# The next group's row transposes ahead of the output projection in four attentions of a two-layer hybrid step on eight cores

## The chip, the cores and the metric

The kernel runs on the eight cores of one Trainium2 chip. Each core takes a share of the requests (two prompt sequences of 256 rows, and half of a 2,048-row sample whose other half it computes only as far as keys and values need it), and the cores exchange nothing while they run. The time is that of the slowest core in device microseconds; lower is better.

## The reference

Two layers of a backbone step. Each layer normalises its rows, applies a shift and a scale that come from a conditioning vector, and multiplies by one input projection into ten parts: queries, keys, values, gates and the inputs of a short convolution and of a pooling branch. The core of it:

```python
xn = _rmsnorm(x, norm_g) * (1 + scl) + shift
proj = xn @ w_in
q, k, v, z_a, h_c, b_c, c_c, z_c, u_p, z_p = jnp.split(proj, SPLIT_IDX, axis=-1)
...
attn = _attend(q, k_all, v_all) * jax.nn.silu(z_a)
conv = b_c * _short_conv(c_c * h_c, conv_w, conv_b) * jax.nn.silu(z_c)
pool = _pool_mix(u_p, pool_w, pool_scale) * jax.nn.silu(z_p)
out = jnp.concatenate([attn, conv, pool], axis=-1) @ w_out
return x + gate * out, k, v
```

Queries and keys are normalised by head and, in the sample, rotated by a two-dimensional rotary table. The width is 1,024, with 8 query heads and 2 key heads of 64. The sample attends to its 2,048 rows and 256 cached ones, 18 tiles of 128 keys.

## The kernel before

Work is cut into groups of 512 rows: `P` the prompt rows, `S` a group of sample rows that is computed in full, `K` a group for keys and values only. All five engines run through one list, `PROGRAM` (line 172). Each entry is a group that is attended, or none, and a plan: units of other work that are laid between the parts of that attention. A sample attention has 72 items (4 pairs of heads by 18 key tiles). TensorE takes them in pairs: scores for two items, values for the two before, then the plan's pieces of these two items. ScalarE computes one exponential per item (128x1024, line 950). Scores use banks 0 to 3 of the accumulation memory, values 4 and 5, and all units of a plan take banks 6 and 7 in turn, so that each unit waits until an engine has emptied the bank of the unit before the last one.

`spread` (line 144) shares the plan's units over the items by the numbers in `COST`, and `("by", 20)` is a mark: what stands ahead of it must be done by item 20, and what stands behind it is shared over the rest, up to item 71. Nothing else sets the order, and each engine does its own part of every unit in the order of the list. The units that matter here:

- `("Y", t)`: VectorE scales four tiles of rows into `ybf` (line 1002, output shown as R). It may start when the products of the group before are out of that memory (`r1_free`), the last of which is GpSimd's at line 1464.
- `("N", t, kp)`, four of them: TensorE transposes eight blocks each into one bank (line 501). ScalarE (line 829) empties the banks of units 0 and 2, VectorE (line 1017) those of 1 and 3, both into `xn`.
- `("XH", t)`, `("H", t)`: GpSimd copies the halo rows, and TensorE multiplies them (line 598). ScalarE (line 876) and VectorE (lines 1132, 1133) read the result.
- `("AT", t, 3)`: transposes of the last head pair of the attention before (line 637), copied into `mix` by VectorE (line 1217). Those of head pairs 0 to 2 follow items 21, 39 and 57 by themselves.
- `("O", t, i, nn)`, eight of them: the output projection of the group attended before (line 650). VectorE multiplies by the gate row (line 1226) and GpSimd adds to the rows (line 1471). `("F", t, i)` is the final norm, with a square on ScalarE (line 912) and a product on VectorE (line 1233).
- `("RL", t)`, `("RM", t)`: GpSimd issues the load of the rotary table (line 1409), and later multiplies the gain into it (line 1414).
- `proj_units(t)`: queries (line 565), gates (line 586), query transposes (line 577) and features (line 613) of the next group, with casts (line 1079), powers (line 1398) and gate products (line 1124).

An `N` unit waits for all four tiles of rows, then for its bank:

```python
e.wait_ge(*at("dve_yb", t, 3))
b = take((t, "n", kp), ("dve_xn" if kp % 2 else "act_xn", t, kp))
```

Of the kernel before, what the change touches and what calls it, by code (L numbers as in the profile page):

```python
# [51 lines left out]
P0, P1 = ("P", 0), ("P", 1)  # L52
K0 = [("K", 0, g) for g in (0, 1, 2, 3)]
S0 = [("S", 0, g) for g in (3, 2, 0, 1)]
K1 = [("K", 1, g) for g in (3, 2, 0, 1)]
S1 = [("S", 1, g) for g in (1, 0)]
# [22 lines left out]
def norm_units(t):  # L79
    return [("Y", t)] + [("N", t, kp) for kp in range(4)] + ([("XE", t)] if t[0] == "K" else [])  # L80
# [14 lines left out]
def halo_units(t):  # L95
    return [("XH", t), ("H", t)]


def proj_units(t, keys=()):
    u = [("Q", t, 0), ("Z", t, 0)] + ([("RM", t)] if t[0] == "S" else []) + [("Q", t, 1)] + list(keys)  # L100
    u += [("QC", t, 0), ("Z", t, 1), ("Z", t, 2), ("QC", t, 1), ("QT", t, 0), ("Q", t, 2), ("Z", t, 3), ("QT", t, 1), ("Q", t, 3)]
    u += [("QC", t, 2), ("f", t, "zp1"), ("f", t, "zp0"), ("QC", t, 3), ("QT", t, 2), ("f", t, "u1"), ("QT", t, 3)]
    u += [("f", t, x) for x in ("u0", "h0", "c0", "h1", "c1")] + [("PO", t, 1)]
    u += [("f", t, x) for x in ("zc0", "b0")] + [("PO", t, 0)] + [("f", t, x) for x in ("zc1", "b1")]
    return u


def mod_units(l, ns):
    u = []
    for n in ns:  # L110
        u += [("MA", l, n, 0), ("MA", l, n, 1)] + ([("MT", l, n - 1)] if n > ns[0] else [])
    return u + [("MT", l, ns[-1])]


def out_units(t, final=False):
    u = []
    for i in range(4):
        u += [("O", t, i, 0), ("O", t, i, 1)]
        if final and i:
            u.append(("F", t, i - 1))  # L120
    return u + ([("F", t, 3)] if final else [])


def mixed_units(out, mod):

    return out[0:2] + mod[0:2] + out[2:5] + mod[2:5] + out[5:8]
# [17 lines left out]
def spread(t, plan):  # L144
# [6 lines left out]
    while rest:  # L151
# [23 lines left out]
                                                      ("KC", P0), ("CK", 0)] + proj_units(P0, [("KT", P0)])),  # L175
    (P0, halo_units(S0[0]) + norm_units(S0[0]) + proj_units(S0[0])[0:2]),
    (None, mod_units(0, (4, 5)) + [("AT", P0, 3)] + proj_units(S0[0])[2:]),
    (S0[0], halo_units(S0[1]) + out_units(P0) + [("by", 20), ("RL", S0[1])] + norm_units(S0[1]) + proj_units(S0[1])),
    (S0[1], halo_units(S0[2]) + [("Y", S0[2]), ("AT", S0[0], 3)] + out_units(S0[0]) + [("by", 20), ("RL", S0[2])]
     + norm_units(S0[2])[1:] + proj_units(S0[2])),  # L180
    (S0[2], halo_units(S0[3]) + [("Y", S0[3]), ("AT", S0[1], 3)] + out_units(S0[1]) + [("by", 20), ("RL", S0[3])]
     + norm_units(S0[3])[1:] + proj_units(S0[3])),
    (S0[3], [("W1",), ("S", K1[0]), ("AT", S0[2], 3)] + mixed_units(out_units(S0[2]), mod_units(1, range(6))) + [("by", 20), ("RL", K1[0]), ("RL", K1[1]), ("RL", K1[2])]
     + mod_units(1, range(6))[5:] + [("by", 46)]
     + norm_units(K1[0]) + [("W3", 1), ("S", K1[1]), ("CK", 1)] + key_phase(K1[0:3], None, (K1[2],)) + [("S", P1)]),
# [2 lines left out]
        ("S", K1[3]), ("KC", P1)] + proj_units(P1, [("KT", P1)])),  # L188
    (P1, norm_units(K1[3]) + [("KV", K1[3], 0), ("KV", K1[3], 1)]),
    (None, [("RM", K1[3]), ("KC", K1[3]), ("AT", P1, 3)] + halo_units(S1[0]) + proj_units(S1[0], [("KT", K1[3])])),  # L190
    (S1[0], halo_units(S1[1]) + [("Y", S1[1])] + out_units(P1, True) + [("by", 20), ("RL", S1[1])] + norm_units(S1[1])[1:] + proj_units(S1[1])),
    (S1[1], [("AT", S1[0], 3)] + out_units(S1[0], True) + [("by", 20)]),
    (None, [("AT", S1[1], 3)] + out_units(S1[1], True)),
]
# [1574 lines left out]
```

## Time and profile before

| | |
|---|---|
| median of 3 runs | 1174.59 us (1174.24 to 1178.46) |
| the profiled execution's own time | 1183.21 us |
| its span, on core 6 (all cores 1168.2 to 1181.6) | 1181.6 us |
| TensorE busy | 876.2 us, 74% |
| ScalarE busy | 622.8 us, 53% |
| VectorE busy | 525.7 us, 44% |
| GpSimd busy | 354.1 us, 30% |

The profile is of one execution, on the slowest core. Its span is the time from the first to the last instruction, and the execution's own time is 1.6 us longer. Engines are named PE (TensorE matmul), PEld (its weight loads), DVE (VectorE), ACT (ScalarE), POOL (GpSimd). Times in rows are microseconds from the start of the span.

### The profile page before, as it was taken

How to read it: one execution, taken by the hardware profiler on the slowest of the kernel's cores; microseconds unless marked ns; L12 is line 12 of the kernel's file. 1: busy time of each engine (PE TensorE's matmuls, PEld its weight loads, DVE VectorE, ACT ScalarE, POOL GpSimd, SP SyncE). 2: the span in 40 equal slices, each digit the busy share in tenths (PEclk: the TensorE clock that was granted, in tenths of full speed). 3: DMA queues.
4: the chain of work that ended last, by engine and by line, in shares of the span. 5: the costliest groups of instructions: out<-in, count | busy, mean ns of one | idle time of the engine just before them, and what ended most of it. 6: DMA issues, size and time to landing. Idle time of an engine off the chain costs nothing.

```text
span 1181.6 us, 21125 instructions; the slowest of 8 cores (1168.2 to 1181.6 us)
## 1 busy us (share of the span) xinstructions
PE 876.2 (74%) x7892; PEld 441.7 (37%) x7996; DVE 525.7 (44%) x955; ACT 622.8 (53%) x800; POOL 354.1 (30%) x405
## 2 busy tenths in 40 slices
PE   1465865879779887988797875758657787889665
PEld 0255433334334443444342343434243343334332
DVE  0057764472365335533552122446755643553113
ACT  0156313116567576767675567634132276676881
POOL 2134520433231233123312202246314342413104
PEclk9987998789799899999998886879978997998897
DMA  8999302842200000000006648806000001000001
GB/s 209 263 259 161 99 1 63 75 60 90 46 1 1 1 10 1 2 1 10 2 2 161 191 127 129 144 1 125 1 1 0 1 25 75 1 1 37 37 2 71
DMA packets 41061, 73.51 MB, mean 62 GB/s; under 512 B 8896, under 2 KB 17344, under 8 KB 40960
## 3 DMA queue, kind: packets, MB, share of 16 engines
q1 hardware_dynamic: 27360, 52.07, 14.7%
q0 software_dynamic: 13600, 20.09, 12.1%
q8 instruction: 64, 1.05, 0.4%
q14 instruction: 37, 0.30, 0.1%
HBM read 78.85 MB, written 9.45 MB: 75 GB/s over the span
## 4 chain that ended last, share of the span: by engine, by line
PE 48%; DVE 13%; ACT 13%; issue 11%; DMA 8%; POOL 4%; SPq 2%; DVEq 1%; another core or an unknown queue 0%; ACTq 0%; POOLq 0%
PE pp L613 9%; PE pp L650 9%; PE pp L749 7%; ACT pt L950 7%; PE pp L718 7%; PE pp L565 4%; DMA wo<-w_ada 3%; PE pp L586 3%; DVE R L1002 2%; ACT xn L829 2%; PE pp L481 2%; SPq L1596 2%; PE pp L542 2%; PE pp L501 2%; PE pp L524 2%
## 5 line engine op out<-in xcount | busy, mean ns | idle before, releaser
L950 ACT ACTIVATE pt<-pp 128x1024 bf16<-128x1024 f32 x448 | 435.6, 1022 | 202.1 <-PE pp L718 182.7
L613 PE MATMUL pp<-xn,wi 128*128 128x512 bf16 x732 | 184.3, 393 | 20.9 <-DVE R L1079 6.8
L1471 POOL TENSOR_TENSOR xb<-R,xb 128x512 f32<-128x512 f32 x56 | 70.9, 1268 | 187.5 <-DVE R L1226 186.8
L749 PEld LDWEIGHTS pp<-V,pt 128*128 128x128 bf16 x2368 | 85.5, 100 | 69.8 <-issue 66.4
L613 PEld LDWEIGHTS pp<-xn,wi 128*128 128x128 bf16 x768 | 71.4, 101 | 103.5 <-issue 12.0
L749 PE MATMUL pp<-V,pt 128*128 128x65 bf16 x2368 | 104.1, 199 | 2.7 <-ACT pt L950 1.8
L1226 DVE TENSOR_TENSOR R<-pp,gbc 128x512 f32<-128x512 f32 x64 | 44.0, 690 | 116.2 <-PE pp L650 114.9
L718 PE MATMUL pp<-qg,KT 64*128 64x512 bf16 x576 | 94.7, 407 | 0.1
L501 PE MATMUL pp<-identb,R 128*128 128x128 bf16 x480 | 47.0, 273 | 49.6 <-DVE R L1002 30.2
L565 PE MATMUL pp<-wi,xn 128*128 128x512 bf16 x239 | 68.7, 421 | 18.1 <-DVE qg L1124 9.1
L1391 POOL TENSOR_SCALAR ss<-ss 128x8 f32<-128x8 f32 x42 | 13.4, 319 | 228.5 <-DVE ss L1042 228.3
L650 PE MATMUL pp<-wo,mix 128*128 128x512 bf16 x236 | 70.3, 409 | 11.1 <-DVE mix L1217 9.8
L1398 POOL TENSOR_TENSOR rs<-ss,half 128x8 f32<-128x8 f32 x42 | 72.3, 1721 | 9.0 <-POOL ss L1391 8.7
L650 PE MATMUL pp<-wo,mixf 128*128 128x512 bf16 x242 | 69.7, 402 | 1.1 <-issue 0.4
L829 ACT ACTIVATE xn<-pp,mdc,gsc_s 128x512 bf16<-128x512 bf16 x60 | 43.0, 781 | 47.1 <-PE pp L501 47.0
L1464 POOL TENSOR_TENSOR mixf<-R 128x512 bf16<-128x512 f32 (+1 forms) x16 | 18.4, 1152 | 161.9 <-DVE R L1189 161.9
L718 PE MATMUL pp<-qg,xb 64*128 64x512 bf16 x288 | 50.9, 403 | 17.2 <-ACT pt L950 16.2
L586 PE MATMUL pp<-wi,xn 128*128 128x512 bf16 x243 | 60.7, 387 | 3.9 <-DVE R L1079 1.9
L501 PEld LDWEIGHTS pp<-identb,R 128*128 128x128 bf16 x480 | 40.3, 126 | 53.3 <-issue 31.6
L481 PE MATMUL pp<-wo,scs 128*32 128x512 f32 x96 | 21.3, 981 | 46.7 <-DMA wo<-w_ada 46.7
L749 PEld LDWEIGHTS pp<-xb,pt 128*128 128x128 bf16 x1152 | 41.7, 100 | 29.0 <-issue 27.2
L749 PE MATMUL pp<-xb,pt 128*128 128x65 bf16 x1152 | 50.6, 199 | 1.4 <-ACT pt L950 1.1
(165 smaller groups left out, 1204.1 us busy)
## 6 DMA issues: line engine op xcount, KB each, us to landing
wo<-w_ada SPq DMA_DIRECT2D x48, 256.0 KB, 6.9
xb<-xs SPq DMA_DIRECT2D x4, 2048.0 KB, 20.4
wi<-w_in POOLq DMA_DIRECT2D x2, 3072.0 KB, 55.0
qg<-w_ada SPq DMA_DIRECT2D x24, 256.0 KB, 4.6
R<-w_ada SPq DMA_DIRECT2D x24, 256.0 KB, 6.3
wi<-w_in POOLq DMA_DIRECT2D x4, 1024.0 KB, 28.7
ys<-xb SPq DMA_DIRECT2D x8, 512.0 KB, 2.6
mixf<-rows POOLq DMA_DIRECT2D x13, 256.0 KB, 9.6
```

Of the source, the lines that this page charges most:

```text
L481: mm = first(e.matmul(banks[b][32 * g:32 * g + 32, :], lhsT=scs32[:, k, :], rhs=wpiece(l, k), start=(kk == 0), stop=(kk == 1), skip_group_ ...
L501: tr = first(e.transpose(bankb[b][:, kk * 512 + i * 128:kk * 512 + (i + 1) * 128], ybf[:, i, (2 * kp + kk) * 128:(2 * kp + kk + 1) * 128], ...
L565: mm = first(e.matmul(banks[b], lhsT=xn[:, k, i * 128:(i + 1) * 128], rhs=wi[:, k, QO:QO + 512], start=(k == 0), stop=(k == 7)))
L586: mm = first(e.matmul(banks[b], lhsT=xn[:, k, i * 128:(i + 1) * 128], rhs=wi[:, k, ZAO:ZAO + 512], start=(k == 0), stop=(k == 7)))
L613: mm = first(e.matmul(banks[b], lhsT=wi[:, k, FEATS[name]:FEATS[name] + 128], rhs=xn[:, k, :], start=(k == 0), stop=(k == 7)))
L650: mm = first(e.matmul(banks[b], lhsT=(mix[:, k, :] if k < 4 else feats(t, k - 4))[:, i * 128:(i + 1) * 128], rhs=wo[:, k, nn * 512:(nn + 1 ...
L718: mm = e.matmul(banks[st + ab], lhsT=KT[64 * ab:64 * ab + 64, kt * 128:(kt + 1) * 128], rhs=q[64 * ab:64 * ab + 64, j, :], start=True, sto ...
L749: mm = e.matmul(banks[4 + ab][:, 66 * i:66 * i + 65], lhsT=pt[:, idx % NPT, ab * 512 + i * 128:ab * 512 + (i + 1) * 128], rhs=V[:, vt, ab, ...
L829: s = e.activation(out=xn[:, k, :], in_=bankb[bank_of[(t, "n", kp)]][:, (k % 2) * 512:(k % 2 + 1) * 512], func=AF.Identity, scale=gsc_s[:, ...
L950: e.activation(out=pt[:, idx % NPT, :], in_=pp[:, st * 512:(st + 2) * 512], func=AF.Exp, scale=0.125)._wait_ge(*at("st", a, idx)).then_inc ...
L1398: e.tensor_tensor(out=rs[:, s, :], in0=ss[:, s, :], in1=half[:], op=ALU.pow).then_inc(*up("pool_rs", *key))
L1471: e.tensor_tensor(out=x, in0=R3[:, m % 2, :], in1=x, op=ALU.add)._wait_ge(*at("dve_om", t, i, nn)).then_inc(*up("pool_acc", t, i, nn))
```

## The change

In the plans of the attentions of `S0[0]`, `S0[1]`, `S0[2]` and `S1[0]` the units that prepare the next group's `xn` move: the scaling of the rows stands first, and the four transpose units stand ahead of the output projection, where they stood behind the mark at item 20. `norm_units(t)[1:]` is the four `N` units without their `Y`.

```diff
-    (S0[0], halo_units(S0[1]) + out_units(P0) + [("by", 20), ("RL", S0[1])] + norm_units(S0[1]) + proj_units(S0[1])),
-    (S0[1], halo_units(S0[2]) + [("Y", S0[2]), ("AT", S0[0], 3)] + out_units(S0[0]) + [("by", 20), ("RL", S0[2])]
-     + norm_units(S0[2])[1:] + proj_units(S0[2])),
...
+    (S0[0], [("Y", S0[1])] + halo_units(S0[1]) + norm_units(S0[1])[1:] + out_units(P0) + [("by", 20), ("RL", S0[1])] + proj_units(S0[1])),
+    (S0[1], [("Y", S0[2])] + halo_units(S0[2]) + [("AT", S0[0], 3)] + norm_units(S0[2])[1:] + out_units(S0[0]) + [("by", 20), ("RL", S0[2])]
+     + proj_units(S0[2])),
...
-    (S1[0], halo_units(S1[1]) + [("Y", S1[1])] + out_units(P1, True) + [("by", 20), ("RL", S1[1])] + norm_units(S1[1])[1:] + proj_units(S1[1])),
+    (S1[0], [("Y", S1[1])] + halo_units(S1[1]) + norm_units(S1[1])[1:] + out_units(P1, True) + [("by", 20), ("RL", S1[1])] + proj_units(S1[1])),
```

The plan of `S0[2]` changes as that of `S0[1]` does. The shares move too: ahead of item 20 stand 76 units of cost instead of 68 (75 instead of 67 in the first and the fourth, which have no `AT`), and behind it 166 instead of 174.

TensorE at the start of the first attention, before. Lines 718 and 749 are scores and values, 598 the halo, and 650 the output projection:

```order
L718 MATMUL pp<-qg,KT 128x512 x4
L598 MATMUL pp<-xh,wi 128x16 x48
L650 MATMUL pp<-wo,mix 128x512 x2
L718 MATMUL pp<-qg,KT 128x512 x4
L749 MATMUL pp<-V,pt 128x65 x16
L650 MATMUL pp<-wo,mix 128x512 x2
L650 MATMUL pp<-wo,mixf 128x512 x4
```

And the same place now, where line 501 is the transposes:

```order
L718 MATMUL pp<-qg,KT 128x512 x4
L598 MATMUL pp<-xh,wi 128x16 x48
L501 MATMUL pp<-identb,R 128x128 x4
L718 MATMUL pp<-qg,KT 128x512 x4
L749 MATMUL pp<-V,pt 128x65 x16
L501 MATMUL pp<-identb,R 128x128 x28
L650 MATMUL pp<-wo,mix 128x512 x2
```

The first four of the 32 transposes stand behind the halo in the first pair of items, and the others in the second pair, with the first quarter of an output unit behind them.

TensorE at the end of the output projection in the first attention, before. Line 637 is the transposes of a head pair, 565 queries, 586 gates:

```order
L650 MATMUL pp<-wo,mix 128x512 x2
L650 MATMUL pp<-wo,mixf 128x512 x4
L718 MATMUL pp<-qg,KT 128x512 x4
L749 MATMUL pp<-V,pt 128x65 x16
L501 MATMUL pp<-identb,R 128x128 x28
L637 MATMUL pp<-identb,att 128x128 x4
L718 MATMUL pp<-qg,KT 128x512 x4
L749 MATMUL pp<-V,pt 128x65 x16
L501 MATMUL pp<-identb,R 128x128 x4
L565 MATMUL pp<-wi,xn 128x512 x6
```

And now:

```order
L650 MATMUL pp<-wo,mix 128x512 x2
L650 MATMUL pp<-wo,mixf 128x512 x4
L718 MATMUL pp<-qg,KT 128x512 x4
L749 MATMUL pp<-V,pt 128x65 x16
L565 MATMUL pp<-wi,xn 128x512 x8
L637 MATMUL pp<-identb,att 128x128 x4
L718 MATMUL pp<-qg,KT 128x512 x4
L749 MATMUL pp<-V,pt 128x65 x16
L586 MATMUL pp<-wi,xn 128x512 x6
```

The first query unit follows the output projection at once. VectorE at the start of the second attention, before, from the last product of the attention ahead (line 1300):

```order
L1300 TENSOR_TENSOR att<-R,qg 128x2x4x64
L1132 TENSOR_TENSOR uh<-hhs,pp 128x32
L1133 COPY uph<-pp 128x32
L1002 TENSOR_SCALAR R<-xb,rstd 128x1024 x4
L1217 COPY mix<-pp 128x512
L1226 TENSOR_TENSOR R<-pp,gbc 128x512 x7
```

And now:

```order
L1300 TENSOR_TENSOR att<-R,qg 128x2x4x64
L1002 TENSOR_SCALAR R<-xb,rstd 128x1024 x4
L1132 TENSOR_TENSOR uh<-hhs,pp 128x32
L1133 COPY uph<-pp 128x32
L1217 COPY mix<-pp 128x512
L1017 TENSOR_SCALAR xn<-pp,gsc_s,mdc 128x512 x4
L1226 TENSOR_TENSOR R<-pp,gbc 128x512 x7
```

The rows stand ahead of the halo's reads, and both evictions of transposes ahead of the output projection's products.

## Rows read from the trace of the kernel before

**Rows 1.** The page's chain of work that ended last, shares by engine.
```profile
PE 48%; DVE 13%; ACT 13%; issue 11%; DMA 8%; POOL 4%; SPq 2%; DVEq 1%; another core or an unknown queue 0%; ACTq 0%; POOLq 0%
```

**Rows 2.** Table by stretch, the four attentions; columns in its first line.
```profile
core 6: us, PE busy (x) PEld busy (x) DVE busy (x) ACT busy (x) POOL busy (x), PEclk, DMA share, GB/s
...
sum 477.00, PE 400.76 PEld 190.55 DVE 218.70 ACT 327.52 POOL 144.53; mean PE 100.19 PEld 47.64 DVE 54.68 ACT 81.88 POOL 36.13
```

**Rows 3.** The same table for stretches of the first to fourth attention, in order.
```profile
294.90:309.03 14.13, 6.30 (x60) 4.56 (x58) 6.52 (x10) 6.19 (x8) 2.59 (x2) 0.66 0.44 94
309.03:313.05 4.02, 4.02 (x25) 1.53 (x25) 0.00 (x0) 1.09 (x2) 0.00 (x0) 0.51 0.02 4
390.50:393.29 2.79, 0.20 (x5) 0.17 (x4) 1.95 (x4) 0.88 (x1) 0.00 (x0) 0.50 0.00 0
393.29:398.25 4.96, 4.96 (x27) 1.91 (x27) 0.69 (x1) 1.17 (x2) 0.68 (x1) 0.50 0.02 3
419.40:427.57 8.17, 3.66 (x62) 2.74 (x60) 2.80 (x6) 6.06 (x8) 2.05 (x2) 1.00 0.13 34
508.10:511.86 3.76, 0.14 (x5) 0.15 (x3) 2.92 (x5) 1.31 (x2) 0.00 (x0) 0.87 0.00 0
511.86:515.73 3.87, 3.87 (x28) 1.50 (x28) 0.66 (x1) 0.61 (x1) 0.00 (x0) 0.68 0.00 0
536.87:546.28 9.41, 4.90 (x63) 3.38 (x61) 2.79 (x6) 6.16 (x8) 2.04 (x2) 0.82 0.11 28
970.34:984.41 14.07, 5.75 (x63) 3.82 (x61) 5.85 (x9) 7.80 (x10) 4.38 (x6) 0.67 0.58 206
984.41:989.08 4.67, 4.67 (x28) 1.84 (x28) 0.00 (x0) 1.74 (x2) 0.00 (x0) 0.53 0.00 0
```

**Rows 4.** TensorE's timeline, first attention: start, us, instructions, idle before and releaser.
```profile
266.82 1.36 PE L598 MATMUL pp<-xh,wi 128*128 128x16 bf16 x48 [2.05 <-POOL xh L1449]
...
299.15 1.12 PE L501 MATMUL pp<-identb,R 128*128 128x128 bf16 x10 [4.17 <-DVE R L1002]
```

**Rows 5.** Timelines of VectorE and of GpSimd, first attention.
```profile
295.12 3.89 DVE L1002 TENSOR_SCALAR R<-xb,rstd 128x1024 bf16<-128x1024 f32 x4
...
265.17 1.15 POOL L1464 TENSOR_TENSOR mixf<-R 128x512 bf16<-128x512 bf16 x1 [2.51 <-DVE R L1189]
```

**Rows 6.** VectorE's timeline, start of the second attention.
```profile
386.90 0.69 DVE L1300 TENSOR_TENSOR att<-R,qg 128x512 bf16<-128x512 f32 x1
...
389.37 2.74 DVE L1002 TENSOR_SCALAR R<-xb,rstd 128x1024 bf16<-128x1024 f32 x4 [0.20 <-issue]
```

**Rows 7.** TensorE's timeline, end of the output projection in the second attention.
```profile
419.40 1.06 PE L501 MATMUL pp<-identb,R 128*128 128x128 bf16 x16
422.13 0.84 PE L501 MATMUL pp<-identb,R 128*128 128x128 bf16 x12 [1.67 <-ACT xn L829]
424.35 0.40 PE L637 MATMUL pp<-identb,att 128*128 128x128 bf16 x4 [1.38 <-ACT xn L829]
...
425.71 0.39 PE L501 MATMUL pp<-identb,R 128*128 128x128 bf16 x4
427.57 1.24 PE L565 MATMUL pp<-wi,xn 128*128 128x512 bf16 x5 [1.47 <-DVE xn L1017]
```

**Rows 8.** Timelines of ScalarE and of VectorE, end of the fourth attention's output projection.
```profile
973.84 1.92 ACT L950 ACTIVATE pt<-pp 128x1024 bf16<-128x1024 f32 x2
...
975.82 1.28 DVE L1233 SCALAR_TENSOR_TENSOR xb<-xb,rstd 128x1024 f32<-128x1024 f32 x1 [0.83 <-POOL rstd L1378]
```

**Rows 9.** Rotary load to landing, first and second attention; GpSimd's use in the second.
```profile
mixf<-rows POOLq DMA_DIRECT2D x1, 256.0 KB, 9.5
...
mixf<-rows POOLq DMA_DIRECT2D x1, 256.0 KB, 3.3
...
435.35 1.26 POOL L1414 TENSOR_TENSOR mixf<-mixf,gtab_s 128x512 f32<-128x512 f32 x1
```

**Rows 10.** TensorE's waits behind the output projection, second attention: us, times, longest.
```profile
PE pp L565 <- DVE qg L1124: 2.3, 2, 1.9
```

More of the change, by code:

```diff
@@ L177 @@
     (None, mod_units(0, (4, 5)) + [("AT", P0, 3)] + proj_units(S0[0])[2:]),
-    (S0[0], halo_units(S0[1]) + out_units(P0) + [("by", 20), ("RL", S0[1])] + norm_units(S0[1]) + proj_units(S0[1])),
-    (S0[1], halo_units(S0[2]) + [("Y", S0[2]), ("AT", S0[0], 3)] + out_units(S0[0]) + [("by", 20), ("RL", S0[2])]
-     + norm_units(S0[2])[1:] + proj_units(S0[2])),
-    (S0[2], halo_units(S0[3]) + [("Y", S0[3]), ("AT", S0[1], 3)] + out_units(S0[1]) + [("by", 20), ("RL", S0[3])]
-     + norm_units(S0[3])[1:] + proj_units(S0[3])),
+    (S0[0], [("Y", S0[1])] + halo_units(S0[1]) + norm_units(S0[1])[1:] + out_units(P0) + [("by", 20), ("RL", S0[1])] + proj_units(S0[1])),
+    (S0[1], [("Y", S0[2])] + halo_units(S0[2]) + [("AT", S0[0], 3)] + norm_units(S0[2])[1:] + out_units(S0[0]) + [("by", 20), ("RL", S0[2])]
+     + proj_units(S0[2])),
+    (S0[2], [("Y", S0[3])] + halo_units(S0[3]) + [("AT", S0[1], 3)] + norm_units(S0[3])[1:] + out_units(S0[1]) + [("by", 20), ("RL", S0[3])]
+     + proj_units(S0[3])),
     (S0[3], [("W1",), ("S", K1[0]), ("AT", S0[2], 3)] + mixed_units(out_units(S0[2]), mod_units(1, range(6))) + [("by", 20), ("RL", K1[0]), ("RL", K1[1]), ("RL", K1[2])]
```

## The prediction

> **What bounds the kernel now.** I read the page first: the chain of work that ended last runs over TensorE for 48% of the span, against 13% each for VectorE and ScalarE [rows 1]. The cores exchange nothing, so the time is that of one core, and I use the profiled one. Next I cut the span by stage. The four attentions that the change touches last 477 us together, and in a mean one of 119 us TensorE is busy for 100.2 and ScalarE for 81.9 [rows 2]. TensorE is therefore the bound in them, but 19 us of each are idle, and what matters is where those lie.
>
> The timeline shows two places in each attention. The first is the end of the output projection: the transposes of the next group, the transpose of the first head pair and the first query matmul stand there one behind the other, and each waits. The second is the start of the attention. I call them N and S, and measured the stretches with the table by stretch [rows 3]. Its column PEclk is the granted clock as a part of 2.4 GHz, so 0.50 is the lower level of 1.2 GHz.
>
> **What N costs now.** From the last work ahead of the transposes to the first query matmul pass 14.13, 8.17, 9.41 and 14.07 us [rows 3]. The work in them is 32 transposes, at the upper level 16 in 1.06 us and so 2.1 us, and the head pair's transposes with the scores and values of one pair of key tiles, 1.4 us from 424.35 to 425.71: 3.5 us [rows 7]. So 10.6, 4.7, 5.9 and 10.6 us are lost, 31.8 in all. In the first attention 4.17 us of it is the wait for the normalised rows, which VectorE starts only at 295.12, behind the last product of the output projection [rows 4, 5]. In the second, the rows lie ready, and TensorE waits 1.67 us for ScalarE to evict the first transposes, then 1.38 and 1.47 us for later evictions [rows 7]. After the first and the fourth, the clock is at the lower level for another 4.02 and 4.67 us at 0.51 and 0.53, which is 2.0 and 2.2 us of lost speed. N costs 36.0 us in all.
>
> **What S costs now.** In the second and third attention VectorE computes the next group's rows (2.74 us) ahead of the copy that the output projection waits for, and TensorE has nothing else to do: 2.79 and 3.76 us [rows 3, 6]. The clock is then at 0.50 and 0.68 for 4.96 and 3.87 us, worth 2.5 and 1.2. S costs 10.3 us. In the first and fourth there is no such wait, since their output projection belongs to an earlier stage. N and S together: **12.6, 10.0, 10.9 and 12.8 us, 46.3 in all**.
>
> **What the change does to them.** No operation is added or removed, and GpSimd and SyncE keep their order. The 32 transposes now fill the slots ahead of the output projection, and behind it comes the first query matmul at once. Term by term, in the order of the attentions:
>
> *First.* VectorE can start the rows when GpSimd has finished its last product, at 265.17 + 1.15 = 266.3, and needs 2.74 us: 269.1 [rows 5, 6]. TensorE has done the halo matmuls at 268.2 [rows 4] and its next instruction is a transpose, so about 1.1 us of wait, with three quarters of the scores of that pair queued behind it. The third unit of transposes needs the bank that ScalarE empties from the first, the same 1.67 us that [rows 7] show. A quarter of an output unit stands in the same pair and needs the next such bank: 1.45 us of eviction less the 0.5 us of the fourth unit, 1.0. The transposes are done at the lower clock, as the first matmuls behind the halo are now, where 32 of them cost another 2.0. Comes back: 5.8.
>
> *Second and third.* The rows are ready 2.74 us after VectorE's last attention product, at 386.90 + 0.69 + 2.74 = 390.4 [rows 6], and TensorE arrives at 390.5 [rows 3]: no more than 0.3 us including the halo's two copies. The copy of the last head pair, which was the wait, now passes under the first transposes. The ScalarE wait of 1.7 stays. The next scores and values (1.1 us) and the rest cover the eviction behind it. For the clock I return 2.0 in the second, where it is down ahead of the place already, and 1.0 in the third. Comes back: 4.0 and 3.0.
>
> *Fourth.* At its start the same as the first, 5.8. But at the end of the output projection ScalarE squares the finished rows for the final norm, and waits for GpSimd's addition: its next two exponentials start only at 973.84 [rows 8]. TensorE would at the upper level have done the first query unit (1.7) and the head pair (0.4) from 970.34 by 972.4, and the scores that follow need the first of these exponentials, 974.8: 2.4 us. The gate unit behind needs the bank that VectorE empties behind its last final product (975.82 + 1.28, then a cast of 0.69, thus 977.8): 1.6 us. The clock would fall with it, 2.5 as after the stretch now. Comes back: 12.3, so that here only 0.5 us is won.
>
> *What is late next.* The rotary table's load is issued at the end of the output projection. In the second attention this is about 419.4, and GpSimd uses the table only at 435.35 [rows 7, 9]. With the transposes gone from there, it is needed up to 8 us earlier in this attention and 14 in the first. It lands 3.3 us after its issue in the second attention, which is enough, but 9.5 us in the first, where gate rows and copied rows are in flight with it [rows 9]. GpSimd stands at that load with the next group's norm powers behind it, and VectorE's rotation and the first query transposes follow. I take 1.0 us in the first attention and nothing in the others; the bounds are 0 and 5. By the Trainium skill (DMA: Bandwidth & Descriptors, "Anatomy of one DMA — SWDGE (gpsimd) path") such a transfer takes about 2.0 us and its bytes over 436 GB/s, an estimated 2.6 us for 256 KB. The quiet 3.3 us is near it and the 9.5 us is not, and the measurement decides; by the page the 1.0 us would be nothing.
>
> **The sum.** 12.6 − 6.8, 10.0 − 4.0, 10.9 − 3.0 and 12.8 − 12.3 are 5.8 + 6.0 + 7.9 + 0.5 = 20.2 us. The profiled execution took 1183.2 us, of which the span is 1181.6; 1183.2 − 20.2 = 1163.0. The median of the runs is 1174.6, 0.9927 of the profiled time, which makes 1154.5, rounded **1155 us**, 1.7% less.
>
> Costed at nothing: the slots behind the output projection hold the same units in the same order, 166 instead of 174 units of cost in 51 slots. Their waits, a dozen of 0.2 to 1.9 us and some 9 us in each attention (the longest in [rows 10]), are for evictions and rotations whose place against the exponentials shifts. ScalarE has slack there. Without it each microsecond of more wait costs four.
>
> **Rivals.**
> (a) *The clock stays up.* If the starts run without a gap that lowers the clock, the 2.0 + 2.0 + 1.0 + 4.5 = 9.5 us of returned clock don't come, and the gain is 29.7 us: 1145. For it: in the second attention the transposes themselves ran at 1.00 through waits of 1.67 and 1.38 us [rows 3, 7]. Against it: at S the clock is down already, in the second attention at 0.50 before the output projection starts.
> (b) *The waits move into the projection behind.* The query chain is cast, squared sums, powers on GpSimd, rotation, transpose, with two banks in turn. If it was the idle N stretch that let this chain and the rotary table get ahead, each attention gives back about 4 more: 16 of the 20 us, 1170, no measurable change. For it: the chain's waits are there now [rows 10], and the load's 9.5 us. Against it: the units keep their order and spacing, and the chain starts with the first query matmul in either order.
> (c) *Slower.* The rotary table is late in every attention, as in the first one's 9.5 us, and holds GpSimd, and with it the rotation, the first query transposes and, through the clock, the matmuls behind: 5 us of wait and 2.5 us of clock in each, 30 in all, less the 20: 1184. It decides from 5 us per attention on. Against it stand the landings of 3.3 us.
>
> **How the numbers follow.** A measurement of this kernel can tell about 0.5%, 5.9 us, from no change. The sum as it stands, give or take 6 us, has a chance of 0.62; (a) 0.13; (b) 0.17, a third of it still over 0.5% faster; (c) 0.05; 0.03 for gains beyond (a). Faster 0.84, within 0.5% 0.11, slower 0.05. The likeliest case's own range is 1149 to 1162. The range of 8 in 10 takes in (a) and most of (b): 1144 to 1169.
>
> **What the changed profile would show.** TensorE's waits for the rows (4.2 us) and for the mix copy (2.6 and 3.6) gone or under 1.2 us; one wait of about 1.7 us for ScalarE's eviction in each attention, now some 5 us after its start; no wait of the first query matmul for VectorE's eviction; in the fourth attention a new wait of scores for exponentials of 2 to 3 us near the end of the output projection; GpSimd held some us by the rotary load in the first attention alone. The attentions should last about 6, 6, 8 and 0.5 us less than now. I am wrong if the stretch behind the output projection grows by more than 2 us in each, if the start stays at the lower clock for longer than the transposes, or if the third unit's wait is repeated for each unit.

## The result and the profile after

The changed kernel takes **1142.13 us** (median of 4 runs, 1139.4 to 1148.3), beside 1176.53 us (1174.24 to 1181.18) for the kernel before on the same chip. The ratio is **0.9696, with a 95% interval of 0.9654 to 0.9739**: 3.0% less time. I had predicted 1155 us, 1.7% less, with 1144 as the lower end of the range. The direction was right, and the gain is 1.8 times the one I worked out. A second set of runs, told of below, has no ratio, since in six of its eight runs cores of at least one die were granted a lower clock and took longer.

The profiled execution took 1140.94 us; I had 1163.0. Its page says for the span and for the chain of work that ended last (to be read beside [rows 1]):

```profile
span 1139.4 us, 21127 instructions; the slowest of 8 cores (1127.2 to 1139.4 us)
...
PE 50%; DVE 14%; ACT 12%; issue 10%; DMA 8%; POOL 4%; SPq 2%; DVEq 1%; ACTq 0%; POOLq 0%
```

TensorE still bounds the kernel, in a span that is 42.2 us shorter. The table by stretch of core 0 cuts each attention at its first query matmul: what lies ahead of it (start and output projection), and what lies behind it (the input projection of the next group). The four attentions follow each other in pairs of lines, and the sum answers to that of [rows 2].

```profile
core 0: us, PE busy (x) PEld busy (x) DVE busy (x) ACT busy (x) POOL busy (x), PEclk, DMA share, GB/s
262.90:298.60 35.70, 29.59 (x342) 15.42 (x346) 12.01 (x22) 23.14 (x26) 10.41 (x10) 0.95 0.20 75
298.60:372.60 74.00, 66.95 (x702) 31.56 (x711) 39.66 (x75) 57.78 (x69) 24.77 (x27) 1.00 0.08 19
372.60:406.10 33.50, 30.25 (x347) 15.95 (x351) 13.58 (x24) 23.32 (x26) 9.89 (x11) 0.95 0.00 1
406.10:480.20 74.10, 66.45 (x697) 31.49 (x708) 38.34 (x74) 57.54 (x68) 24.56 (x27) 1.00 0.02 5
480.20:512.70 32.50, 30.08 (x346) 15.94 (x350) 13.59 (x25) 23.25 (x26) 9.82 (x11) 0.95 0.01 2
512.70:586.20 73.50, 66.28 (x697) 31.58 (x708) 39.27 (x74) 57.62 (x68) 24.53 (x27) 1.00 0.02 5
901.40:940.10 38.70, 33.47 (x340) 17.29 (x346) 13.86 (x23) 25.62 (x31) 12.04 (x14) 0.82 0.01 2
940.10:1020.60 80.50, 69.45 (x704) 32.62 (x713) 42.43 (x78) 59.54 (x70) 27.23 (x31) 0.96 0.11 37
sum 442.50, PE 392.51 PEld 191.84 DVE 212.73 ACT 327.82 POOL 143.26; mean PE 49.06 PEld 23.98 DVE 26.59 ACT 40.98 POOL 17.91
```

The four attentions take 442.5 us where they took 477.0, and TensorE is idle for 50.0 us of it (442.50 − 392.51) where it was for 76.2 [rows 2]. To see more than one core, I cut every core's profile in the same way and took the median of the eight; from here on "a median core" means that:

| us | 1st | 2nd | 3rd | 4th | sum |
|---|---|---|---|---|---|
| ahead of the first query, before | 44.0 | 41.3 | 40.4 | 44.0 | 169.7 |
| after | 38.6 | 33.3 | 32.3 | 38.8 | 143.0 |
| TensorE idle in it, before / after | 9.5 / 5.1 | 7.3 / 2.9 | 8.3 / 2.0 | 9.8 / 4.7 | 34.9 / 14.7 |
| behind the first query, before | 77.4 | 75.7 | 76.5 | 77.5 | 307.1 |
| after | 74.0 | 74.3 | 73.7 | 80.4 | 302.4 |
| TensorE idle in it, before / after | 8.7 / 6.2 | 9.0 / 6.7 | 8.3 / 6.2 | 8.7 / 10.0 | 34.7 / 29.1 |

The lengths are to be read with care. The head pair's transposes with the scores and values of one pair of items, 1.4 us of work at the upper clock [rows 7], stand ahead of the first query matmul in the kernel before and behind it now. So each length ahead falls by this work alone, and each one behind grows by it. The idle times hold no work, and the argument below goes by them.

Taken core by core, the four attentions go from 477.1 to 444.3 us, 32.8 less. TensorE's idle time in them goes from 69.6 to 43.8 us, 25.8 less, and the other 7.0 us are the same work done faster. The last attention, whose plan is unchanged, is 1.4 less, and the attention of `S0[3]`, which holds the key stages of the second layer and is called the stage between the two groups from here on, 1.7 less. Together that is 35.9 us, and the ratio makes 0.0304 × 1176.5 = 35.8. That the two agree so closely is partly chance: the time is that of the slowest core, that stage alone differs by 8 to 12 us from core to core in both kernels, and what lies ahead of the first attention is another 2.2 us shorter.

**Ahead of the output projection.** TensorE's timeline, start of the first attention (core 0; start, us, instructions, idle before and releaser; [rows 4] before):

```profile
267.66 0.59 PE L501 MATMUL pp<-identb,R 128*128 128x128 bf16 x4 [1.20 <-DVE R L1002]
...
270.02 1.07 PE L501 MATMUL pp<-identb,R 128*128 128x128 bf16 x12
272.34 1.07 PE L501 MATMUL pp<-identb,R 128*128 128x128 bf16 x16 [1.26 <-ACT xn L829]
274.79 0.38 PE L650 MATMUL pp<-wo,mix 128*128 128x512 bf16 x1 [1.38 <-ACT xn L829]
```

The 4.17 us of [rows 4] are 1.20, and two waits for ScalarE's evictions follow, one of a transpose and one of the output projection. The second attention in the same view. Its transposes start 4.5 us after the attention does, where those of [rows 7] started 33.4 us after it:

```profile
377.08 1.07 PE L501 MATMUL pp<-identb,R 128*128 128x128 bf16 x16 [0.83 <-DVE uph L1133]
379.41 1.63 PE L501 MATMUL pp<-identb,R 128*128 128x128 bf16 x16 [1.26 <-ACT xn L829]
...
383.19 0.81 PE L650 MATMUL pp<-wo,mix 128*128 128x512 bf16 x3 [0.19 <-issue]
```

The output projection no longer waits for the head pair's copy. In the fourth attention the two exponentials are late behind the norm's square, as [rows 8] let expect. First TensorE's timeline at the end of its output projection, then ScalarE's:

```profile
940.14 1.89 PE L565 MATMUL pp<-wi,xn 128*128 128x512 bf16 x8
...
944.70 0.39 PE L718 MATMUL pp<-qg,xb 64*128 64x512 bf16 x2 [2.45 <-ACT pt L950]
945.62 0.39 PE L718 MATMUL pp<-qg,xb 64*128 64x512 bf16 x2 [0.52 <-ACT pt L950]
...
947.97 0.63 PE L586 MATMUL pp<-wi,xn 128*128 128x512 bf16 x1 [1.27 <-DVE R L1079]
```

```profile
942.59 1.06 ACT L912 ACTIVATE xb<-xb 128x1024 bf16<-128x1024 f32 x1 [2.57 <-POOL xb L1471]
...
943.65 1.92 ACT L950 ACTIVATE pt<-pp 128x1024 bf16<-128x1024 f32 x2
```

**Behind the output projection.** This is what I had not expected. TensorE's waits there in the second attention (us, times, longest), first of the feature matmuls (line 613) in the kernel before on core 6, then the same in the changed kernel on core 0:

```profile
PE pp L613 <- DVE R L1079: 1.7, 1, 1.7
...
PE pp L613 <- ACT R L894: 1.3, 1, 1.3
...
PE pp L613 <- DVE R L1165: 0.7, 1, 0.7
PE pp L613 <- ACT R L889: 0.6, 1, 0.6
...
PE pp L613 <- DVE R L1159: 0.3, 1, 0.3
```

```profile
PE pp L613 <- DVE R L1159: 1.8, 1, 1.8
...
PE pp L613 <- DVE R L1079: 0.5, 1, 0.5
```

Of four waits of 0.6 to 1.7 us one is left, with 0.5, and the one for line 1159, 0.3 us before, has grown to 1.8. The wait of [rows 10] is 2.0 us now. The units and their order are the same, and only the shares differ: 166 units of cost in 51 items instead of 174, so 3.25 an item instead of 3.41.

### The profile page after: what moved, and what is told of

Same layout as the page of the kernel before. It is cut to its first block, busy times and chain, and to the rows that moved or that the text cites. A ratio compares the mean times of both kernels' runs of the same rounds, so it can differ in the third digit from the quotient of the medians.

```text
span 1139.4 us, 21127 instructions; the slowest of 8 cores (1127.2 to 1139.4 us)
## 1 busy us (share of the span) xinstructions
PE 868.2 (76%) x7894; PEld 442.2 (39%) x7996; DVE 521.0 (46%) x955; ACT 622.5 (55%) x800; POOL 353.2 (31%) x405
## 3 DMA queue, kind: packets, MB, share of 16 engines
q0 software_dynamic: 13600, 20.09, 12.2%
## 4 chain that ended last, share of the span: by engine, by line
PE 50%; DVE 14%; ACT 12%; issue 10%; DMA 8%; POOL 4%; SPq 2%; DVEq 1%; ACTq 0%; POOLq 0%
PE pp L613 10%; PE pp L650 9%; PE pp L749 7%; PE pp L718 7%; ACT pt L950 6%; PE pp L565 5%; DMA wo<-w_ada 3%; PE pp L586 3%; DVE R L1002 2%; ACT xn L829 2%; PE pp L481 2%; SPq L1596 2%; PE pp L501 2%; PE pp L524 1%; PE pp L542 1%
## 5 line engine op out<-in xcount | busy, mean ns | idle before, releaser
L613 PE MATMUL pp<-xn,wi 128*128 128x512 bf16 x730 | 180.9, 391 | 11.5 <-DVE R L1159 7.1
L565 PE MATMUL pp<-wi,xn 128*128 128x512 bf16 x237 | 67.4, 420 | 11.4 <-DVE qg L1124 7.7
L501 PE MATMUL pp<-identb,R 128*128 128x128 bf16 x480 | 44.2, 264 | 41.5 <-DVE R L1002 25.4
L650 PE MATMUL pp<-wo,mix 128*128 128x512 bf16 x228 | 67.3, 400 | 8.2 <-DVE mix L1217 4.0
L650 PE MATMUL pp<-wo,mixf 128*128 128x512 bf16 x252 | 69.6, 398 | 0.4 <-issue 0.2
L1464 POOL TENSOR_TENSOR mixf<-R 128x512 bf16<-128x512 f32 (+1 forms) x16 | 18.5, 1155 | 153.6 <-DVE R L1189 153.6
```

The costliest lines, as they stand in the source:

```text
L501: tr = first(e.transpose(bankb[b][:, kk * 512 + i * 128:kk * 512 + (i + 1) * 128], ybf[:, i, (2 * kp + kk) * 128:(2 * kp + kk + 1) * 128], ...
L565: mm = first(e.matmul(banks[b], lhsT=xn[:, k, i * 128:(i + 1) * 128], rhs=wi[:, k, QO:QO + 512], start=(k == 0), stop=(k == 7)))
L613: mm = first(e.matmul(banks[b], lhsT=wi[:, k, FEATS[name]:FEATS[name] + 128], rhs=xn[:, k, :], start=(k == 0), stop=(k == 7)))
L650: mm = first(e.matmul(banks[b], lhsT=(mix[:, k, :] if k < 4 else feats(t, k - 4))[:, i * 128:(i + 1) * 128], rhs=wo[:, k, nn * 512:(nn + 1 ...
```

## The experiments

After the result I had two theories of the unpredicted gain, the idle time that had gone behind the first query. **Spacing:** the new shares put the units at other places in the fixed rhythm of the item pairs, and this takes waits away. **Flow:** the transposes' new place does it, because the chain behind no longer starts from a stall at a lowered clock. The mark `("by", 20)` separates them: moved to 22 in the changed order it gives 166 units of cost in 49 items, 3.39 an item, nearly the 3.41 of before; moved to 18 in the order of before it gives 174 in 53, 3.28, nearly the 3.25 of the changed kernel. Each experiment is timed against the kernel before on its own chip, and since these chips had before at medians from 1176.5 to 1194.6 us, ratios are compared and not times.

**The changed order with the mark at 22**, in the four plans:

```diff
- ... + out_units(P0) + [("by", 20), ("RL", S0[1])] + proj_units(S0[1])
+ ... + out_units(P0) + [("by", 22), ("RL", S0[1])] + proj_units(S0[1])
```

> The changed kernel with the mark behind the output projection at item 22 instead of 20. This gives back the spacing that the kernel before had (3.62 units of cost per item ahead of the mark and 3.39 behind it, against 3.58 and 3.41 before, and 4.00 and 3.25 in the changed kernel), while the transposes stay ahead of the output projection. Theory 1, the spacing behind the mark is what took 2.1 to 2.5 us of TensorE's idle time out of the stretch from the first query matmul to the end of each attention: the idle time there goes back from 6.2 to 8.5 us in the first three attentions and from 10.0 to about 12.3 in the fourth, and the kernel takes 9 to 12 us more than the changed one, 1151 to 1154. Theory 2, it is the absence of the transposes and their evictions from that stretch, whatever the spacing: the idle time stays at 6.2 to 6.7 and the time at 1142, within 3.

Measured: 1164.76 us, ratio 0.9849 (0.9799 to 0.9899). On a median core the four attentions take 460.9 us. Behind the first query TensorE is idle for 9.6, 9.9, 9.2 and 12.2 us, 0.9 more than before in each of the first three and 3.5 more in the fourth, while the idle time ahead stays gone (15.7 us in all). TensorE's waits there in the second attention, on core 2:

```profile
PE pp L577 <- DVE qg L1124: 2.4, 1, 2.4
PE pp L613 <- DVE R L1079: 1.7, 1, 1.7
...
PE pp L613 <- ACT R L894: 1.3, 1, 1.3
PE pp L613 <- DVE R L1165: 0.7, 1, 0.7
PE pp L613 <- ACT R L889: 0.6, 1, 0.6
```

The four waits of the kernel before are back, each with the length that it had before, and the query transposes (line 577) wait 2.4 us where they waited 0.9 in the kernel before and in the changed one. Nothing but the mark differs from the changed kernel, so the places of the units carry this: 16.6 of the 32.8 us go with the mark, and 16.2 us are left for the move at nearly the spacing of before. The timelines show how one such wait comes and goes. The first is that of the changed kernel (core 0), the second that of this experiment (core 2), each where the feature matmuls begin in the second attention. The scores and values between are left out where the dots stand:

```profile
433.67 1.46 PE L565 MATMUL pp<-wi,xn 128*128 128x512 bf16 x6
434.97 0.39 PE L637 MATMUL pp<-identb,att 128*128 128x128 bf16 x4
...
437.03 1.24 PE L613 MATMUL pp<-xn,wi 128*128 128x512 bf16 x5 [0.54 <-DVE R L1079]
```

```profile
436.04 0.39 PE L637 MATMUL pp<-identb,att 128*128 128x128 bf16 x4
...
437.40 1.03 PE L565 MATMUL pp<-wi,xn 128*128 128x512 bf16 x4
440.14 0.61 PE L613 MATMUL pp<-xn,wi 128*128 128x512 bf16 x2 [1.71 <-DVE R L1079]
```

The first feature unit needs the bank that VectorE's cast (line 1079) of the last query unit empties. The transposes of the finished head pair have their fixed place behind item 39. In the changed kernel the last query matmuls stand just ahead of them, in the same pair of items, so that these transposes and the next pair's scores and values pass while VectorE casts, and 0.54 us of wait is left. With the mark at 22 the last four query matmuls fall into the next pair of items. The transposes then stand ahead of them, nothing stands between them and the feature unit, and the wait is 1.71 us.

**The order of before with the mark at 18:**

```diff
- ... + out_units(P0) + [("by", 20), ("RL", S0[1])] + norm_units(S0[1]) + proj_units(S0[1])
+ ... + out_units(P0) + [("by", 18), ("RL", S0[1])] + norm_units(S0[1]) + proj_units(S0[1])
```

> The kernel before, with its transposes behind the output projection, and only the mark moved from item 20 to 18: 4.00 units of cost per item ahead of it, as in the changed kernel, and 3.28 behind it, against 3.25 there. Theory 1, spacing: the idle time of TensorE between the first query matmul and the end of each attention falls from 8.7 to about 6.3 us as in the changed kernel, and the time falls by about 10 us to 1167, with the losses at the transposes and at the start unchanged. Theory 2, absence of the transposes: that idle time stays at 8.3 to 9.0 and the time at 1176, within 3.

Measured: 1167.76 us, ratio 0.9865 (0.9816 to 0.9913). The four attentions take 464.9 us on a median core: one number, with the order kept, brings 12.2 us. The time is the one that I expected of the spacing, but it did not come as expected. Idle behind the first query is 7.7, 8.0, 7.7 and 7.7 us, which is 3.7 less in all and lies between what the two theories had. Another 3.7 us are gone ahead of the first query (31.2 us for 34.9), where I had expected no change, and the other 4.8 us are work done faster. Against it the changed kernel is 20.6 us less. So at like shares the move is worth 16.2 us (3.39 and 3.41 an item) or 20.6 (3.25 and 3.28), and the prediction had 20.2.

**The rows' scaling alone.** It moves ahead in the first attention, and in the second and third behind the head pair's copy; the transposes stay where they were.

```diff
-    (S0[0], halo_units(S0[1]) + out_units(P0) + [("by", 20), ("RL", S0[1])] + norm_units(S0[1]) + proj_units(S0[1])),
+    (S0[0], [("Y", S0[1])] + halo_units(S0[1]) + out_units(P0) + [("by", 20), ("RL", S0[1])] + norm_units(S0[1])[1:] + proj_units(S0[1])),
-    (S0[1], halo_units(S0[2]) + [("Y", S0[2]), ("AT", S0[0], 3)] + out_units(S0[0]) + ...
+    (S0[1], halo_units(S0[2]) + [("AT", S0[0], 3), ("Y", S0[2])] + out_units(S0[0]) + ...
```

> The kernel before with its transposes where they were; only VectorE's scaling of the rows moves: to the head of the plan in the first attention, and behind the copy of the last head pair in the second and third. The fourth is as before. My sum expects the 4.2 us wait in the first attention gone, with 2 us of lost clock, and in the second and third the waits for the mix copy (2.6 and 3.6 us, of which some 0.8 stay) and 1 to 2 us of clock each: 6 + 4 + 4 = 14 us, 1162. ScalarE's evictions still hold TensorE for 1.7 and 1.4 us at the end of the output projection and VectorE's for 1.5. The rival, that the waits at the rows and the copy only hide one for ScalarE's evictions or exponentials behind them: half of that or less, 1169 or more.

Measured: 1172.12 us, ratio 0.9928 (0.9891 to 0.9965), 8.5 us less where I had expected 14. The first attention is 6.6 us shorter, as expected. The second gains 2.8, and the third nothing. In the third the wait for the copy is gone: its first stretch falls from 40.4 to 38.1 us. But TensorE's clock is lower. The table by stretch on core 2, ahead of and behind the first query:

```profile
487.80:525.90 38.10, 33.09 (x374) 16.87 (x372) 14.24 (x26) 26.46 (x29) 11.74 (x12) 0.88 0.03 8
525.90:604.70 78.80, 70.50 (x686) 31.34 (x686) 39.93 (x73) 54.85 (x64) 23.02 (x25) 0.95 0.01 1
```

The granted clock on a median core is 0.88 and 0.95, and in the kernel before 0.96 and 0.98, which takes back the 2.3 us that the start had won. So here a shortened wait brought its time only where the clock also stayed up.

**The transposes apart.** The third and fourth unit stood close behind the first two, and waited for their evictions. Two more marks, in all four plans, give each two units their own pair of items, and let a pair of items pass before the output projection:

```diff
- ... + norm_units(S0[1])[1:] + out_units(P0) + ...
+ ... + norm_units(S0[1])[1:3] + [("by", 4)] + norm_units(S0[1])[3:] + [("by", 6)] + out_units(P0) + ...
```

> The changed kernel with the four transpose units in two pairs: two of them done by item 4, two by item 6, and the output projection behind, so that scores and values of a pair stand between the second and third unit and between the fourth and the output projection. ScalarE's evictions should then be covered. If the waits in the changed kernel (1.3 us for the third unit in all four attentions, 1.2 for the rows and 1.4 for the output projection's bank in the first and fourth) are worth their length: 1.3 + 1.3 + 3.9 + 3.9 = 10 us less plus some clock, 1130 or lower. The rival, that ScalarE stays behind by its evictions and TensorE meets the same delay at the next scores: less than 3 us, 1139 to 1145.

Measured: 1139.01 us, ratio 0.9641 (0.959 to 0.9692). The table by stretch on core 2 for the stretches ahead of the first query, in the first and fourth attention:

```profile
264.40:297.10 32.70, 30.20 (x347) 16.09 (x346) 12.42 (x22) 22.80 (x26) 10.40 (x11) 0.95 0.23 82
888.60:922.20 33.60, 30.30 (x346) 16.09 (x347) 13.91 (x23) 25.36 (x31) 12.00 (x14) 0.95 0.01 1
```

They take 6 and 5 us less than on a median core of the changed kernel, and the clock in both is 0.95 where it was 0.82. Only 2.7 and 1.3 us of this is idle time; the rest is work done faster. The four attentions are 434.0 us on a median core, 10.3 less than the changed kernel's. By the ratios the gain over the changed kernel is 6.5 us, and the two intervals overlap. In this execution the slowest core is set elsewhere: in the stage between the two groups, where the cores differ from 133 to 155 us. TensorE's longest waits for loads in it, on core 4 (the slowest), then on core 6:

```profile
PE pp L481 <- DMA R<-w_ada: 12.0, 3, 7.5
...
PE pp L481 <- DMA qg<-w_ada: 6.3, 2, 4.0
```

```profile
PE pp L481 <- DMA R<-w_ada: 4.2, 4, 1.6
...
PE pp L481 <- DMA qg<-w_ada: 2.4, 1, 2.4
```

**The last norm later.** On the changed kernel, the final norm of the last of the four tiles of rows moves behind the second query unit in the fourth attention, so that its square no longer delays exponentials:

```diff
- ... + out_units(P1, True) + [("by", 20), ("RL", S1[1])] + proj_units(S1[1])
+ ... + out_units(P1, True)[:-1] + [("by", 20), ("RL", S1[1])] + proj_units(S1[1])[0:4] + [("F", P1, 3)] + proj_units(S1[1])[4:]
```

> The changed kernel with one unit moved in the fourth attention: the final norm of the last prompt tile (square on ScalarE, power on GpSimd, product on VectorE) stands behind the first query unit, the first gate unit and the second query unit instead of at the end of the output projection. In the changed kernel TensorE waits there 2.5 and 0.5 us for exponentials and 0.9 for a bank. If the square is what holds the exponentials, these go, and the stretch from the first query matmul to the end of the fourth attention falls from 80.5 to about 76, with the clock staying up to 74 to 75, as in the first three. The rival, that GpSimd's additions or the copy out of the finished rows hold ScalarE and VectorE wherever the unit stands: 79 or more. The whole: 1142 less 4 to 6, where the weight loads' spread by core (10 us) leaves it to be seen.

Measured: 1149.87 us, ratio 0.9758 (0.971 to 0.9806). The fourth attention takes 121.6 us instead of 119.2, where I had expected at least 4 us less. The wait for exponentials is gone, but the norm's product now stands ahead of the query's rotation. VectorE's timeline (core 2), and then TensorE's waits in the fourth attention of the same core:

```profile
950.50 1.28 DVE L1233 SCALAR_TENSOR_TENSOR xb<-xb,rstd 128x1024 f32<-128x1024 f32 x1 [3.22 <-POOL rstd L1378]
951.70 0.68 DVE L1048 TENSOR_TENSOR R<-R,rs 128x512 bf16<-128x512 bf16 x1
```

```profile
PE pp L577 <- DVE qg L1124: 3.4, 1, 3.4
PE pp L586 <- DVE R L1079: 2.1, 1, 2.1
```

VectorE waits 3.22 us for GpSimd's power with the rotation behind it, and the longest wait of the query transposes (line 577) is 3.4 us, where it was 0.9. One stall was traded for another, and the expectation missed it.

**The transposes apart and the last norm later, together:**

> The transposes apart in two pairs of items (which alone took 5, 1, 0.5 and 5 us from the four attentions) together with the final norm moved as in the run above. If the two act in different places they add: fourth attention 114.4 less 4 to 5, thus about 110, and the attentions together about 17 us shorter than in the changed kernel. If the gain in the fourth is the same slack twice: 113 or more.

Measured: 1142.04 us, ratio 0.9623 (0.9547 to 0.9699), four attentions of 434.0 us on a median core. With the transposes apart, the later norm costs or brings nothing that can be seen: the fourth attention is 115.0 us, beside 114.4 without it. I had expected 110 if the two gains add.

**The changed order with the mark at 18** (the same edit as in the first experiment, with 18 for 20):

> The changed kernel with the mark at item 18: 4.47 units of cost per item ahead and 3.13 behind it, against 4.00 and 3.25. Theory 1, the waits behind the mark are set by where each feature and query unit falls against the pairs of items, so they change with the spacing but not in proportion: idle time there somewhere between 5 and 9 us instead of 6.2, the single waits at other units. A plain slack theory, in which more room for each unit's evictions means less waiting: 5.5 or less in every one of the first three attentions, and 2 to 3 us less in all.

Measured: 1183.71 us, ratio 1.0032 (1.0007 to 1.0057). The whole gain is gone: the four attentions take 480.8 us. It is the largest miss of the expectations, which had 5 to 9 us of idle time behind the first query or less. It is 11.8, 11.8, 11.7 and 16.3 us. TensorE's two largest waits there in the second attention, on core 2 (us, times, longest):

```profile
PE pp L613 <- DVE R L1159: 3.4, 1, 3.4
PE pp L565 <- DVE qg L1124: 3.2, 3, 2.1
```

**The modulation behind the output projection.** In the stage between the two groups of attentions, units that read the next layer's modulation weights (line 481) are mixed with the output projection. Here, on top of the transposes apart and the later norm, they all stand behind it:

```diff
- ... + mixed_units(out_units(S0[2]), mod_units(1, range(6))) + [("by", 20), ("RL", K1[0]), ("RL", K1[1]), ("RL", K1[2])]
-     + mod_units(1, range(6))[5:] + [("by", 46)]
+ ... + out_units(S0[2]) + [("by", 20), ("RL", K1[0]), ("RL", K1[1]), ("RL", K1[2])]
+     + mod_units(1, range(6)) + [("by", 46)]
```

> The last but one version (transposes apart, final norm later) with one more move in the attention between the third and the fourth of the change: the second layer's modulation, whose weights are loaded piece by piece while it runs, stands behind the output projection at items 20 to 45 instead of mixed with it and up to 46. In the profiles TensorE waits 6 to 20 us for these loads, and the attention with the key stages lasts 133 to 158 us from core to core, which decides which core is the slowest. If the wait is for loads that start late and would land under other work: that stretch falls by 5 to 15 us on the slow cores, the spread of the cores narrows, and the whole is 1120 or less. The rival, that the loads are bound by the shared memory bandwidth and each waits for the bank of the one before: the same waits, only later, and 0 to 3 us.

Measured: 1148.98 us, ratio 0.9738 (0.9701 to 0.9775). The stage takes 158 us on a median core instead of 139, where I had expected 5 to 15 us less or no change. On core 2 TensorE waits 18.3 us for the modulation weights, where it was 6.1 without this edit, and 11.4 us for the load of cached keys (line 629), where it was 2.2. This is no way to the 20 us by which the cores differ there.

**The changed order with the mark at 21:**

> The changed kernel with the mark at item 21: 3.80 units of cost per item ahead of it and 3.32 behind. At 18, 20 and 22 the idle time between the first query matmul and the end of the first three attentions was 11.5, 6.2 and 9.5 us. Theory 1, the units' places against the pairs of items decide: some value of its own between 5 and 12, with single waits at other units, in no order with its neighbours. A smooth optimum at 20: 7 to 8.5 us, and a time of 1150 to 1155.

Measured: 1170.5 us, ratio 0.982 (0.9742 to 0.9897), four attentions of 460.7 us on a median core. TensorE is idle behind the first query for 8.2, 8.5, 8.2 and 11.1 us, which fits either theory and decides nothing between them.

**The order of before with the mark at 22:**

> The kernel before with the mark at item 22: 3.24 units of cost per item ahead of it and 3.55 behind. It completes the comparison of order and mark (before at 18 and 20, changed at 18, 20 and 22). If the move of the transposes is worth a fixed 17 us, as between the changed kernel at 22 and the kernel before at 20, which have almost the same spacing behind the mark (3.39 and 3.41), then this one lies above the changed kernel at 22 by that much or more: 1180 to 1200. If the gain of the changed kernel is all in the mark, it lies within 5 of 1165.

Measured: 1184.32 us, ratio 0.9928 (0.9877 to 0.998), four attentions of 468.0 us on a median core. The kernel before took 1194.55 us on this chip, so the expected times are read by the attentions. The wider spacing made the order of before 9.1 us faster, not slower, and the move is worth 7.1 us at this mark, where I had 17 or 0 to 5.

**The changed kernel again, and the transposes apart again,** beside the last two on one chip:

> The changed kernel once more, for a comparison on one chip with the transposes apart: 1142, 3.0% below the kernel before.

> The transposes apart once more. By the attentions alone it is 10 us shorter than the changed kernel on every core (5, 1, 0.5, 5, less about 1 in the last). If the slowest core is set by the sum, 1132; if by the key stages' loads, whose spread of 10 to 20 us between cores falls where it will: 1135 to 1142, and the core median 10 us lower all the same.

Measured for the first: 1166.24 us, without a ratio. Its profile shows 443.4 us for the four attentions of a median core, as at first 444.3. For the second: 1146.42 us, ratio 0.9611 (0.9549 to 0.9673), 434.2 us for the attentions, beside 434.0 at first. The attentions repeat within 1 us, and against the changed kernel's 0.9696 the gain of the transposes apart is 10 us by this ratio, where it was 6.5.

All marks together, four attentions of a median core:

| mark | 18 | 20 | 21 | 22 |
|---|---|---|---|---|
| order of before | 464.9 | 477.1 | | 468.0 |
| changed order | 480.8 | 444.3 | 460.7 | 460.9 |

## Why the prediction was right in its direction and too small

**The waits ahead of the first query: right.** In the rows of N and S TensorE is idle for 31.4 us [rows 3], and the prediction left 11.6 us of waits there: 3.8 in the first and the fourth attention and 2.0 in the others. So 34.9 − 19.8 = 15.1 us of idle time should be left ahead of the first query; 14.7 are. Piece by piece: for the rows in the first attention I had 1.1 us, and it is 1.20. For ScalarE's eviction I had 1.7, and it is 1.26. For the next bank of the output projection I had 1.0, and it is 1.38. In the second attention I had at most 0.3 us ahead of the transposes, and it is 0.83, for the halo copies. The order at the start of each attention worked as described.

**The clock: a little better than taken.** Of its 20.2 us the prediction had 14.8 in idle time (19.8 less 5.0 of new waits behind the first query) and 5.4 in speed. Measured are 25.8 and 7.0 us, so the speed is 1.6 us better. Rival (a) had this cause and nearly the right time, 1145 us, but it wanted all of the 9.5 us of returned clock. Its nearness in time is chance. In the first and the fourth attention, where it wanted 2.0 us each at the start, the granted clock of a median core is 0.82 ahead of the first query, lower than the 0.86 of before; core 0, with 0.95 in the first, is better off there than the others. In the second and third it is 0.95.

**The fourth attention's exponentials: right.** I expected 2.4 us of wait, and 2.45 and then 0.52 are in the trace. The gate unit's wait behind, taken as 1.6, is 1.27 on core 0, and it is for line 1079, the cast behind the final product, as described. The clock fell behind them, as taken: core 0's granted clock is 0.64 from 945 to 950 us and 0.68 from 950 to 955.

**The rotary table: cost nothing.** I took 1.0 us. GpSimd's timeline in the first attention, core 0:

```profile
307.80 1.26 POOL L1414 TENSOR_TENSOR mixf<-mixf,gtab_s 128x512 f32<-128x512 f32 x1 [2.71 <-DMA mixf<-rows]
```

GpSimd is held 2.71 us by the load, as described, which landed 7.4 us after its issue, and in the second attention 3.2. In the fourth it is held 0.8 us, where I had nothing. But TensorE is idle behind the first query for 6.2 us in the first attention and for 6.7 in the second, where the load held nothing up: no loss by it can be seen. The Trainium skill (DMA: Bandwidth & Descriptors, "Anatomy of one DMA — SWDGE (gpsimd) path") makes an estimated 2.6 us of 256 KB; the quiet landing comes near it and the 7.4 us does not. Rival (c) needed 5 us in each attention and falls.

**The step that failed** is "Costed at nothing: the slots behind the output projection hold the same units in the same order, 166 instead of 174 units of cost in 51 slots". The order does stay, and the waits don't. TensorE's idle time behind the first query was to rise by 5.0 us (1.0 for the table, 2.4 and 1.6 in the fourth), and it fell by 5.6: by 2.5, 2.3 and 2.1 us in the first three attentions, while the fourth rose by 1.3 with its 4.2 us of new waits. These 10.6 us are most of the 12.6 by which the sum fell short; 0.4 us of idle time ahead and the 1.6 us of speed are the rest. The reason given for nothing, that the units keep their order, was not enough, since the waits depend on where the shares put each unit between the scores, the values and the head pairs' fixed transposes.

The mark at 22 in the changed order, nearly the spacing of before, comes close to the prediction's own case: idle time ahead falls by 19.2 us there (forecast 19.8), behind it rises by 6.2 (forecast 5.0), and the whole is 16.2 us (forecast 20.2). Rival (b) had named this place, with the opposite sign: that the waits there would grow. In that experiment they do, but by 0.9 us in each of the first three attentions and not by 4.

**What stays open.** Spacing and order do not add up to a fixed value for each. The same move is worth 32.8 us at mark 20, 7.1 at mark 22 and −15.9 at mark 18, and 16 or 21 when like shares are compared. So the units of cost in an item are not the cause by themselves; the place of each unit is. The lone wait that I followed shows the mechanism for one of the four waits, and the first experiment shows that all four come back with the mark. The other three I did not follow, and why mark 18 is so much worse than 20 in the changed order, I did not resolve unit by unit. A version with the places of the units fixed by hand would settle it, and none was run.

## What to carry to other kernels

When a unit leaves a list that is shared out by cost, the others move too, and this can be worth as much as the move itself: test the mark alone, in both orders, before crediting the move. Work whose inputs are ready did better here ahead of work that can cover its evictions, and better still with a pair of items between units that share a bank. That version, the transposes apart, repeated at 0.9641 and 0.9611; with it and with the two kernels built on it the attentions are the shortest here (434.0, 434.0 and 433.3 us). Before you take a wait from one engine, look at what stands behind the moved instruction on the next one: the later norm shows a stall that merely changed its queue.

## What the runs showed of the hardware

A shorter wait can go with a lower clock. With only the rows' scaling moved, TensorE was idle for 5.0 us instead of 8.3 at the third attention's start, and the granted clock was 0.88 and 0.95 in its two stretches instead of 0.96 and 0.98, with no net gain. The first attention, with the same kind of edit, went from 0.86 to 0.91 and gained. With the transposes apart the fourth attention's start ran at 0.95 where the changed kernel's had 0.82, and won 5 us, though only 1.3 us of idle time went.

The same loads reach the cores at different times. In one execution with the transposes apart TensorE waited 18.3 us for the modulation weights on one core and 6.6 on another, and the stage took 155 and 133 us. Since the time is that of the slowest core, gains of a few us in the attentions are partly hidden behind this.
